# Twenty 32-column products placed between the first products of the first MLP

### What does this kernel compute?

```python
for l in range(DEPTH):                         # DEPTH = 2
    if l == N_A_LAYERS:
        k_band, v_band = shared_kv(h, norm_kv_g, w_kv, b_kv)
    hn = rms_norm(h, norm_mix_g[l])
    if l < N_A_LAYERS:
        h = h + pool_mixer(hn, pool_w[l], pool_scale[l])
    else:
        h = h + window_attention(hn, k_band, v_band, ...)
    h = h + sq_relu_mlp(rms_norm(h, norm_mlp_g[l]), w_up[l], w_down[l])
return rms_norm(h, norm_f_g)

def sq_relu_mlp(xn, w_up, w_down):             # 1024 -> 4096 -> 1024
    u = jax.nn.relu(xn @ w_up)
    return (u * u) @ w_down
```

### Which lines change?

A helper `light_product` multiplies the float32 identity (128x128, as weights) with its own first 32 columns into bank 0, where nothing reads it. It is called after every dense product of the first half of blocks 0 and 1 (eight times), after every second one of their second half (four), after every fourth one of blocks 2 and 3 (four), and after each of the four blocks' low products (four).

```diff
-WARM_UP, FILL, WARM_N = 4, 1, 384
+WARM_UP, FILL, WARM_N, LIGHT_N = 4, 1, 384, 32
...
-            def high_weights(p, dst, moving, chunks=range(8), first=True):
+            def light_product():
+                pe.matmul(bank[0][:, 0:LIGHT_N], ident[:, :], ident[:, 0:LIGHT_N], start=True, stop=True)
+
+            def high_weights(p, dst, moving, chunks=range(8), first=True, light=None):
...
                 for c in chunks:
                     pe.matmul(dst[:, 0:2 * L0], hi[:, c, :], moving[:, c, :], start=first and c == 0, stop=False)
+                    if light and (c + 1) % light == 0:
+                        light_product()
...
             pe.wait_ge(a_lo, 4)
             for f in range(2):
-                high_weights(UP0 + f, bank[4 + f], acts, range(4))
+                high_weights(UP0 + f, bank[4 + f], acts, range(4), light=1)
...
             pe.wait_ge(a_lo, DC)
             for f in range(2):
-                high_weights(UP0 + f, bank[4 + f], acts, range(4, 8))
+                high_weights(UP0 + f, bank[4 + f], acts, range(4, 8), light=2)
             for f in range(2, 4):
-                high_weights(UP0 + f, bank[4 + f], acts)
+                high_weights(UP0 + f, bank[4 + f], acts, light=4)
             for f in range(4):
                 low_weights(UP0 + f, bank[4 + f], acts).then_inc(multiplied, 1)
+                light_product()
```

### Where does the old version spend its time?

The page is one execution under the profiler, slowest core; times in us unless marked ns, Lnnn a source line. Parts: engine busy times, 40 slices in busy tenths (PEclk is TensorE's granted clock), DMA queues, the critical chain, the costliest instruction groups (busy, mean ns, idle before and its releaser), DMA issues.

```text
span 306.6 us, 4994 instructions; the slowest of 8 cores (305.5 to 306.6 us)
## 1 busy us (share of the span) xinstructions
PE 298.6 (97%) x1902; PEld 276.0 (90%) x1902; DVE 251.5 (82%) x351; ACT 217.4 (71%) x348; POOL 11.2 (4%) x29
## 2 busy tenths in 40 slices
PE   8999999999998999999999999999999999999992
PEld 4999999999998999999999889778888889999982
DVE  3498999999399976778776799888988899969664
ACT  3785777765377765666755788887999999946732
POOL 5000001010000000000002020000000000000000
PEclk9999999999999999999999999999999999999999
DMA  7999999999967998865755997099999999999601
GB/s 165 278 357 333 330 314 291 221 292 262 352 243 260 289 306 267 256 222 213 270 206 216 314 332 255 4 266 321 331 331 328 325 344 332 338 337 337 248 1 68
DMA packets 12375, 82.46 MB, mean 269 GB/s; under 512 B 1664, under 2 KB 1808, under 8 KB 2880
## 3 DMA queue, kind: packets, MB, share of 16 engines
q1 hardware_dynamic: 11488, 79.96, 79.2%
q0 software_dynamic: 608, 1.99, 3.4%
q10 hardware_dynamic: 256, 0.19, 0.2%
HBM read 80.83 MB, written 1.31 MB: 268 GB/s over the span
## 4 chain that ended last, share of the span: by engine, by line
issue 46%; PE 31%; DVE 12%; DMA 8%; ACT 1%; POOL 1%; POOLq 0%; DVEq 0%; ACTq 0%
PE banks L700 15%; PE banks L707 9%; DMA raw<-in_weights 6%; DVE split L1021 5%; DVE tmp_s L1090 2%; DVE tmp_a L1086 2%; DVE sq L1095 2%; PE banks L688 2%; DMA x<-in_x_tok 1%; PE banks L676 1%; PE banks L760 1%; DVE square_sum L1076 1%; PE banks L768 1%; PE banks L769 1%; PE banks L770 1%
## 5 line engine op out<-in xcount | busy, mean ns | idle before, releaser
L1021 DVE TENSOR_TENSOR split<-raw,split 128x1024 fp32r<-128x1024 f32 x130 | 155.0, 1221 | 27.8 <-ACT split L406 27.3
L406 ACT ACTIVATE split<-raw 128x1024 fp32r<-128x1024 f32 x128 | 130.8, 1053 | 39.0 <-PE banks L707 22.8
L700 PE MATMUL banks<-sq,split 128*128 128x384 f32 x256 | 50.4, 339 | 0.9 <-DVE sq L1095 0.9
L700 PE MATMUL banks<-acts,split 128*128 128x384 f32 x256 | 50.7, 340 | 0.0
L700 PEld LDWEIGHTS banks<-sq,split 128*128 128x128 f32 x256 | 43.0, 189 | 1.1 <-DVE sq L1095 1.1
L700 PEld LDWEIGHTS banks<-acts,split 128*128 128x128 f32 x256 | 43.6, 189 | 0.3 <-DVE acts L1055 0.3
L707 PEld LDWEIGHTS banks<-sq,split 128*128 128x128 f32 x256 | 33.0, 191 | 0.0
L707 PE MATMUL banks<-sq,split 128*128 128x192 f32 x256 | 33.0, 271 | 0.0
L707 PE MATMUL banks<-acts,split 128*128 128x192 f32 x256 | 32.6, 271 | 0.0
L707 PEld LDWEIGHTS banks<-acts,split 128*128 128x128 f32 x256 | 32.6, 191 | 0.0
L768 PE MATMUL banks<-split,sq 128*128 128x256 f32 (+1 forms) x96 | 30.5, 318 | 0.0
(11 more groups left out here) (167 smaller groups left out, 383.5 us busy)
## 6 DMA issues: line engine op xcount, KB each, us to landing
raw<-in_weights SPq DMA_DIRECT2D x64, 1024.0 KB, 9.1
raw_layer<-in_weights SPq DMA_DIRECT2D x5, 1024.0 KB, 11.5
raw_query<-in_weights SPq DMA_DIRECT2D x4, 1024.0 KB, 12.9
pool_w<-in_pool_w SPq DMA_DIRECT2D x1, 1024.0 KB, 9.7
raw<-in_weights SPq DMA_DIRECT2D x2, 512.0 KB, 12.4
diag_dram<-diag POOLq DMA_DIRECT2D x1, 768.0 KB, 11.1
x<-in_x_tok SPq DMA_DIRECT2D x1, 512.0 KB, 6.5
bias<-diag_dram POOLq DMA_DIRECT2D x2, 256.0 KB, 15.4
```

Source lines behind the costliest of these rows:

```text
L406: act.activation(split[:, p % SPLIT, 0, :], raw_pair(j)[:, p % 2, :], ACT.Copy).then_inc(w_hi, 1)
L700: pe.matmul(dst[:, 0:2 * L0], hi[:, c, :], moving[:, c, :], start=first and c == 0, stop=False)
L1021: dve.tensor_tensor(split[:, p % SPLIT, 1, :], raw_pair(p // 2)[:, p % 2, :], split[:, p % SPLIT, 0, :].bitcast(F32), ALU.subtract).then_i ...
```

### How fast was the old version?

| | |
|---|---|
| time, median of 2 runs | 309.01 us (308.84 to 309.17) |
| the profiled execution: its own time | 308.36 us |
| its span on the slowest core (7) | 306.6 us |
| spans of the eight cores | 305.5 to 306.6 us |
| TensorE busy, share of the span | 298.6 us, 97% |
| VectorE busy | 251.5 us, 82% |
| ScalarE busy | 217.4 us, 71% |

### Faster or slower?

Run time went up by 1.4%.

The kernel now takes 312.62 us (median of 11 runs; before 309.01 us, median of 10). The ratio to before is 1.0141, with a 95% interval of 1.0103 to 1.018: slower by 1.4%.

What follows compares the result with a forecast made beforehand. TensorE was taken to bound the kernel where the change acts, VectorE's fixed order after it. Seventeen products at 0.22 us make 3.7 us, less 0.3 us: 309.0 + 3.4 = 312.4 us, between 310.4 and 313.6 us.

Steps and rivals of the forecast that it cites:

- the path by which it reaches the end: After the first pair's release, VectorE's fixed order of splits and activation steps sets the chain, starting later by TensorE's delay.
- The price of a light product: On TensorE, two float32 passes at 0.11 us each, the weight load's floor whatever the columns: 0.22 us a product.
- The number of products that count: Seventeen of twenty stand ahead of the low products releasing the first pair, 3.7 us; three behind fit in later slack.
- The wait that was to be swallowed: TensorE's wait of 0.3 us for the activations is swallowed, leaving 3.4 us net of 3.7 us.
- No clock to win: The core that ends last was already granted a clock of 0.999, so there is none to be won.
- The other side: Light passes load behind dense streams, under 0.05 us each: at most 1.7 us, mostly regained by VectorE; 309.3 us.

### Why was the prediction right?

The time went up by what the prediction said in kind and nearly in size (312.4 us forecast, 312.62 us measured). The price of a product was forecast rightly; the path by which it reaches the end was not, and that the sum came so near is in part luck. The main cause: each of the twenty light products holds TensorE for 0.22 us, the time of two uncovered weight loads, in a stretch where TensorE's own fixed sequence sets the end; on core 0 the way from the first dense product to column block 5, the second behind the four that the change touches, grew from 12.04 to 16.48 us, and the span from the start of the pooling products, TensorE's last work ahead of the change, to the end by 4.28 us.

- **The price of a light product: right, and for the reason given.** I had read 0.22 us from an older float32 product of two passes with up to 112 columns (0.11 us a pass), on the ground that a pass lasts at least as long as the next weight load. With 128 columns instead of 32 nothing changed (16.51 us to block 5); with one pass instead of two the price halved (0.107 us, 14.17 us to block 5); with all twenty in a row a product still cost 0.22 us, so mixing float32 products with the dense ones isn't what costs. So it is the number of loads that costs, not the columns, as far as 128 of them. The Trainium skill's page "TensorE: Matmul & The Clock Gate", section "LDWEIGHTS", states that a load's time goes by the weights' columns, columns / 1.2 ns. For 128 columns that is an estimate of 0.107 us, and the measured 0.107 us agrees.
- **The number of products that count: wrong.** I let seventeen of the twenty count, since three stand behind the products that release the first pair of blocks, and I held that from there on VectorE's fixed order sets the end. All twenty count. With all of them moved behind the release of the first two pairs, core 0 took 297.59 us from the pooling products on, where the changed kernel had 297.53 us and the kernel before 293.25 us. VectorE's idle time ahead of the first pair grew by 3.8 us on that core (1.2 to 5.0), just what seventeen products cost; the end moved by more, because it did not hang on it.
- **Where that error came from.** I read the chain of waits of the slowest core alone, and there it does run through VectorE. The chain of that core (7) before, with its starts and durations in us:

```profile
62.14 1.15 DVE split L1021
...
63.31 19.63 DMA raw<-in_weights
...
98.94 0.56 DVE sq L1095
...
99.55 1.67 PE banks L700 x8
```

  One weight transfer took 19.63 us there; VectorE had freed its buffer at 63.3 us, so the chain goes back through VectorE. At 99.55 us TensorE's next weight load had waited 1.1 us for VectorE, which no other core's did, and the core ended later by that: 306.6 - 12.31 = 294.3 us from the pooling products on, while the other seven took 293.1 to 293.3 us. On those the chain through the first MLP is TensorE's alone, block after block without a gap, 1.42 us for the high and 0.87 us for the low products. TensorE needs 2 x 2.29 = 4.58 us for a pair of blocks; VectorE began its pairs on core 7 at 30.14, 34.24, 39.47 and 43.57 us, 4.48 us apart on average. With two engines so close the chain names whichever lost a moment last; that is the likely reading of core 7. But TensorE's own stream has no gap in which a delay could be made up: between 60 and 104 us it was busy for 44.00 of 44.00 us on core 0.
- **The wait that was to be swallowed: wrong.** I took off 0.3 us because TensorE had waited for activations behind the small product of the bias table. The 0.3 us stayed, with the activations ready long before. That product loads weights of 32 x 16, and when the light products were given 32 weight columns instead of 128, the load of the dense weights behind each was uncovered in the same way (0.55 us for a dense and a light product instead of 0.40 us). That the wait has this cause is the likeliest reading, and wasn't tried by itself.
- **The sum.** 17 x 0.22 - 0.3 = 3.4 us was forecast; 20 x 0.22 = 4.4 us is what TensorE lost. The medians differ by 3.6 us and the ratio's 1.41% is 4.4 us; the interval holds both. That the median's difference is the smaller fits the profiled runs, where the slowest core before carried the 1.1 us of the late transfer and the slowest after carried none (306.6 to 310.5 us, 3.9 us). How often that happens in other runs isn't shown. So the near hit is in part luck: the forecast lay 1.0 us under what TensorE's stream lost, by the three products and the 0.3 us, and the medians' difference happened to lie 0.8 us under it too.
- **No clock to win: right.** The stretch of the first dense products ran at a granted clock of 1.00 on all eight cores in the profiles before and after, the full 2.4 GHz level, so mixing light products into their beginning had nothing to give back there.
- **The other side, that the light products' passes hide their loads behind the dense products and cost under 0.05 us each:** it fell. A pass cost 0.11 us. By the timeline of the loads the first of its two begins before the dense product ahead has ended; its second and the next dense one have only a pass of 32 columns each to hide behind, which showed as 0.02 us where it was one pass.

### What carries over to other kernels?

A product of few columns cost TensorE weight loads here, not columns: count the passes (a float32 product had two) and price each at the load's time, 0.107 to 0.111 us for 128 weight columns. Before a delay is sized by where it sits, read the chain of an ordinary core too: the slowest core may be slow for a reason of its own, and its chain then names an engine that sets nothing on the others. Where two engines need nearly the same time for a round (4.58 and 4.48 us here), don't count on the release points between them: the delay of TensorE reached the end whether it stood ahead of VectorE's release or behind it.

### What did the hardware show that was not expected?

A load of narrower weights was dearer than a wide one: 0.36 us instead of 0.22 us a light product, as its load waited for the product ahead to end. By the Trainium skill's figure above (columns / 1.2 ns), 32 columns are an estimate of 0.027 us a load; how much the load alone takes can't be told from rows in which it waits, but its price in the stream went up where that estimate would have it go down.

And with light products the clock fell on some cores. In the run with all twenty behind block 3, core 1's TensorE did nothing but light products from 27.08 to 33.04 us. Its stretches (from:to, length, busy us of PE, PEld, DVE, ACT and POOL with instruction counts, then the granted clock, the DMA share and GB/s):

```profile
17.30:27.10 9.80, 9.80 (x70) 9.23 (x68) 8.50 (x13) 6.10 (x10) 0.00 (x0) 1.00 1.00 324
27.10:29.60 2.50, 2.50 (x25) 2.50 (x24) 2.50 (x3) 2.50 (x5) 0.00 (x0) 1.00 0.97 354
29.60:33.00 3.40, 3.40 (x18) 3.40 (x18) 3.37 (x7) 2.21 (x4) 0.00 (x0) 0.51 1.05 349
33.00:36.40 3.40, 3.40 (x14) 3.40 (x13) 1.02 (x2) 0.00 (x0) 0.00 (x0) 0.50 1.00 325
36.40:41.00 4.60, 4.60 (x33) 4.60 (x33) 1.08 (x3) 1.44 (x2) 0.00 (x0) 0.99 0.51 185
```

The clock fell to 0.5, the 1.2 GHz level, at 29.6 us, in the midst of light products, with TensorE counted as busy throughout, and stayed there into the dense products until 36.4 us. The core took 313.0 - 12.11 = 300.9 us from the pooling products on, 3.3 us more than core 0 of the same run, whose clock stayed at 1.00 through the same row of light products. Cores 2 to 7 of that run fell to 0.5 as well, from 0.81.

A row isn't needed for it. With light products of 32 weight columns, set singly between the dense ones, the clock fell to 0.5 on five of the eight cores, all of which stood at 0.81 before. On core 2:

```profile
17.30:22.30 5.00, 5.00 (x28) 2.97 (x28) 5.00 (x9) 4.50 (x8) 0.00 (x0) 0.84 0.97 324
22.30:32.50 10.20, 10.20 (x36) 6.61 (x34) 2.63 (x3) 0.41 (x1) 0.00 (x0) 0.51 0.97 333
```

With 128 weight columns between dense products, in one pass or two and with 32 or 128 columns, no core of the three profiled runs fell to 0.5 there. Why one core falls and the next doesn't with the same products, as cores 0 and 1 above, stays open. Two of the eleven timed runs of the changed kernel, 316.59 and 315.22 us, had one core 4.0 and 2.9 us longer than the next (314.8 and 313.5 us); they left no trace, so whether the clock fell there isn't known.
